# Router sums split around the expert counts, and two attention gates moved into the attention, in a three-layer kernel

## What was changed

In the routers the sums of the first weight set go between the two halves of the residual copy and the sums of the second behind the rank products, in place of idle products (3 to 0 in the first layer, 7 to 3 in the second); the first half of the residual copy no longer waits for the second half's tokens. Two memsets of DVE go from ahead of the logits to behind the selection. In the first layer the idle products at the start are gone. The last two element-wise passes of each state half, which add the two rotated parts, are gone: PE takes both parts, with twice as many products in `ssm_out`. `ssm_out` runs in halves between the gate tiles; gate tiles 2 and 3 are made as filler in the attention, stored by a copy, and their sigmoid is taken in place later.

```diff
+EARLY_GATES = (4, 5, 6, 7, 0, 1)
-STREAM = (["u", "q", "k", "v", "g0", "g1", "g2", "g3", "glu", "ps", ...
+STREAM = (["u", "q", "k", "v", "g2", "g3", "g0", "g1", "glu", "ps", ...
...
+            def residual_start(b):
                 pe.wait_ge(bank_free[b], before_moe[e][b])
                 mm(psum[:, b, :], (ident if e == "e1" else alpha_id)[:, :], x_sb[...], start=True, stop=False, ...)
...
             after(pe, "pool", "alpha_id")
             if e != "e1":
-                after(pe, "vec", e + "_tok")
-            for b in range(4): ...
+                after(pe, "vec", e + "_tok0")
+            for b in range(2):
+                residual_start(b)
+            if e != "e3":
+                after(pe, "pool", f"router{int(e[1]) + 1}")
+                open_bank(pe, e + "sums")
+                column_sums(0)
+            if e != "e1":
+                after(pe, "vec", e + "_tok")
+            for b in range(2, 4):
+                residual_start(b)
             if e == "e3":
                 idle_products(0, 5)
-            else:
-                ... both column sums ...
...count and rank...
-            idle_products(1, 3 if e == "e1" else 7)
-            for b in range(4, 8):
+            if e != "e3":
+                close_bank(column_sums(1), e + "sums")
+            idle_products(1, {"e1": 0, "e2": 3, "e3": 7}[e])
+            for b in (4, 7):
                 pe.wait_ge(bank_free[b], before_moe[e][b])
...
-        idle_products(7, 16)
         after(pe, "pool", "ident")
         for th in range(TH):
             after(pe, "vec", f"h_tok{th}")
             turn_to_T("hT", h_tok, which=(2 * th, 2 * th + 1))
-        idle_products(7, 3)
...
-        def ssm_out(q):
+        def ssm_out(q, halves=(0, 1)):
...
+                for n, src in enumerate((ws[:, half, :, :, :], rotated[half])):
+                    for c_ in range(2):
+                        for jj in range(4):
+                            last = mm(psum[...], c_cols[:, c_, 4 * q + jj, :], src[:, c_, jj, :],
+                                      start=(n == 0 and c_ == 0), stop=(n == 1 and c_ == 1))
...
-        gate(0); gate(1); ssm_in(2); ssm_out(1); gate(2); gate(3); ssm_in(3); gate(4); ssm_out(2)
-        gate(5); gate(6); gate(7); ssm_out(3)
+        gate(4); ssm_out(1, (0,)); ssm_in(2); gate(5); ssm_out(1, (1,)); gate(6); ssm_in(3); ssm_out(2, (0,))
+        gate(7); ssm_out(2, (1,)); gate(0); ssm_out(3, (0,)); gate(1); ssm_out(3, (1,))
...
         def glu_and_ssm():
-            for _ in range(4):
-                yield
+            yield from late_gate(2)
             pe.wait_ge(flag("gelu"), NQ)
             for n in range(2):
                 yield from to_T_steps(chunk(pe, "glu", 512), ...)
-            for _ in range(4 * (SIGMOID_AT + 2) - 12):
-                yield
+            yield from late_gate(3)
...
-        attention("at1", 8, ya, {SIGMOID_AT: glu_gates})
+        attention("at1", 8, ya, {SIGMOID_AT - 2: lambda: late_gate(2), SIGMOID_AT - 1: lambda: glu(0), SIGMOID_AT: sigmoids,
+                                 SIGMOID_AT + 2: lambda: late_gate(3)})
+        evacuated(ac, "gate", 3)
+        step(act(gates[:, 6:8, :], gates[:, 6:8, :], ACT.Sigmoid))
...
-                counted(tt(tmp, c_both, zs, ALU.mult))
-                n0 = counted(tt(w_[:, 0, :, :], s_t, zs[:, 1, :, :], ALU.mult))
-                n1 = counted(tt(w_[:, 1, :, :], s_t, zs[:, 0, :, :], ALU.mult))
-                ve.wait_ge(chain, n0)
-                counted(tt(w_[:, 0, :, :], tmp[:, 0, :, :], w_[:, 0, :, :], ALU.subtract))
-                ve.wait_ge(chain, n1)
-                step(tt(w_[:, 1, :, :], tmp[:, 1, :, :], w_[:, 1, :, :], ALU.add))
+                counted(stt(out=w_[:, 0, :, :], in0=zs[:, 1, :, :], scalar=-1.0, in1=s_t, op0=ALU.mult, op1=ALU.mult))
+                counted(tt(w_[:, 1, :, :], s_t, zs[:, 0, :, :], ALU.mult))
+                step(tt(rotated[half], c_both, zs, ALU.mult))
                 tell(f"ssm_state{2 * q + half}")
                 if half == 0:
+                    between()
...
-        ssm_skip(0)
-        ssm_states(1)
-        ssm_skip(1)
-        ssm_states(2) ...
+        for q in range(1, NQ):
+            ssm_states(q, lambda: ssm_skip(q - 1))
+        ssm_skip(NQ - 1)
```

More of the change, by code:

```diff
@@ L81 @@
 NVEC = _n
-STREAM = (["u", "q", "k", "v", "g0", "g1", "g2", "g3", "glu", "ps", "pa", "wo0", "wo1"],
+STREAM = (["u", "q", "k", "v", "g2", "g3", "g0", "g1", "glu", "ps", "pa", "wo0", "wo1"],
           ["c3", "c0", "c1", "c2", "w2o0", "w2o1"],
@@ L178, in _build @@
     PT_buf = sb("PT_buf", [P, 2, 2, T])
+    rotated = [a.rearrange("p (c j t) -> p c j t", c=2, j=4) for a in
+               (rows[:, 1, :], PT_buf[:, :, :, :].rearrange("p a b t -> p (a b t)"))]
     P_buf = rows[:, :, :].rearrange("p a (b t) -> p (a b) t", b=4)
@@ L331, in _build @@
         use2("u", n)
+    use(("gains",), 7)
     for q in range(NQ):
@@ L338, in _build @@
             use2(w, th)
-    use2("gains")
     use2("f")
@@ L346, in _build @@
     use2("F")
-    for n in range(2 * NQ):
+    for n in EARLY_GATES + (2,):
         use2("gate", n)
@@ L351, in _build @@
     use2("glu", 1)
+    use2("gate", 3)
     for n in range(4):
@@ L515, in _build @@
         + ["e3_sum", "ln32_var0", "x_final0", "x_final1", "x_final"],
-        "act": ["x_sq0", "x_rms0", "x_sq1", "x_rms1", "ssm_dt", "ssm_mag", "ssm_sin", "qk_rms", "f_ln", "x1_sq0", "x1_rms0", "x1_sq1", "x1_rms1", "e1_ge", "e1_p2", "x2_0", "x2_1"]
+        "act": ["x_sq0", "x_rms0", "x_sq1", "x_rms1", "ssm_dt", "ssm_mag", "ssm_sin", "qk_rms", "f_ln", "glu_sigmoid", "gate3_sigmoid", "x1_sq0", "x1_rms0", "x1_sq1", "x1_rms1", "e1_ge", "e1_p2", "x2_0", "x2_1"]
         + [f"conv_gate{n}" for n in range(MT)] + ["conv_std", "ln21_std0", "ln21_std1", "e2_ge", "e2_p2", "e2_hi", "e2_mid0", "e2_mid1", "ln22_std0", "x3_0", "ln22_std1", "x3_1",
                                                   "ln31_std0", "ln31_std1", "e3_ge", "e3_p2", "e3_hi", "e3_mid0", "e3_mid1", "ln32_std0", "ln32_squares1", "ln32_std1"],
-        "pool": ["no_sum", "ident", "c_zeros", "masks", "alpha_id", "powers_low", "tap_id", "router1", "router2", "router_done2", "router3", "tap_w", "spans", "router_done3"]}
+        "pool": ["ident", "c_zeros", "masks", "alpha_id", "no_sum", "powers_low", "tap_id", "router1", "router2", "router_done2", "router3", "tap_w", "spans", "router_done3"]}
     finished = {who: flag(who + "_finished") for who in milestones}
@@ L697, in step @@
             po.wait_ge(made, n[0])
-        step(po.memset(no_sum[:, :], 0.0))
-        finish(po, "pool", "no_sum")
         step(po.memset(ident[:, :], 0.0))
@@ L733, in _ @@
         finish(po, "pool", "alpha_id")
+        step(po.memset(no_sum[:, :], 0.0))
+        finish(po, "pool", "no_sum")
         after(po, "vec", "ssm_powers2")
@@ L964, in moe @@
             close_bank(last, e + "logits")
-            after(pe, "pool", "alpha_id")
-            if e != "e1":
-                after(pe, "vec", e + "_tok")
-            for b in range(4):
+            def residual_start(b):
                 pe.wait_ge(bank_free[b], before_moe[e][b])
@@ L972, in moe, with column_sums @@
                    start=True, stop=False, skip_group_check=True)
+            def column_sums(c):
+                w = (routers[int(e[1])], wr_shift)[c]
+                for k in range(KD):
+                    last = mm(psum[:, plan[(e + "sums",)][0], c * NR:(c + 1) * NR], ones[:, :], w[:, k, :],
+                              start=(k == 0), stop=(k == KD - 1))
+                return last
+            after(pe, "pool", "alpha_id")
+            if e != "e1":
[6 more added lines that the diff above has]
+                column_sums(0)
+            if e != "e1":
+                after(pe, "vec", e + "_tok")
+            for b in range(2, 4):
+                residual_start(b)
             if e == "e3":
                 idle_products(0, 5)
-            else:
[L976 to L981, removed]
             b = open_bank(pe, e + "count")
@@ L1021, in moe @@
             gather(0, 1)
+            for b in (5, 6):
+                pe.wait_ge(bank_free[b], before_moe[e][b])
             def memory_keys():
@@ L1240, in ssm_in @@
                         close_bank(last, "bu", q, 2 + jj)
-        def ssm_out(q):
-            b = open_bank(pe, "y", q)
-            for half in range(2):
+        def ssm_out(q, halves=(0, 1)):
+            b = open_bank(pe, "y", q) if 0 in halves else plan[("y", q)][0]
+            for half in halves:
                 after(pe, "vec", f"ssm_state{2 * q + half}")
[L1246 to L1249, removed]
+                for n, src in enumerate((ws[:, half, :, :, :], rotated[half])):
+                    for c_ in range(2):
+                        for jj in range(4):
+                            last = mm(psum[32 * jj:32 * jj + 32, b, half * HALF_T:(half + 1) * HALF_T], c_cols[:, c_, 4 * q + jj, :],
```

(70 more changed lines are left out.)

## The program it belongs to

```python
# first block
h = rmsnorm(x, norm_mix_g)
q, k, v, f, u_ssm, g_attn, g_ssm = split(h @ w_in)        # 512, 512, 512, 8, 512, 1024, 1024 columns
y_attn = forgetting_attention(norm(q), norm(k), v, f + b)  # 8 heads of 64, causal, queries in blocks of 128
# state-space mixer: per group, complex diagonal state
Bu = B_bar @ u;  state_t = A_bar * state_{t-1} + Bu_t
y = Re(C @ state) + D * u;  y = gelu(y);  y_ssm = y * sigmoid(y @ w_glu)
mixed = sigmoid(g_attn) * (y_attn @ w_proj_attn) + sigmoid(g_ssm) * (y_ssm @ w_proj_ssm)
x = x + mixed @ w_out
x = x + moe(rmsnorm(x, norm_ffn_g))
# second and third block: x = layer_norm(a * x + mix(x)); x = layer_norm(a * x + moe(x))

def moe(x):      # top group of 4, then top 2 of its 8 experts
    g_idx = argmax(x @ w_rg + b_rg);  e_sel = (x @ w_re + b_re)[g_idx]
    w = softmax(top2(e_sel)) * softmax(group logits)[g_idx]
    return sum over the two experts e of w_e * (silu(x @ w_gate[e]) * (x @ w_up[e])) @ w_down[e]
```

## The kernel as it stood

| | before |
|---|---|
| median of 3 runs | 1717.15 us |
| the profiled execution, its span | 1714.65 us, 1712.9 us |
| PE busy | 1601.9 us (94%) |
| DVE busy | 522.1 us (30%) |
| ScalarE (ACT) busy | 273.3 us (16%) |
| bandwidth in slices 4 to 8 of 42.8 us (from 128 us on) | 147, 166, 217, 410, 421 GB/s |
| bandwidth in slices 12 to 16 (from 471 us on) | 160, 34, 312, 422, 422 GB/s |

### One profiled run, no edit

The page is one execution under the profiler, slowest core; times in us unless marked ns, Lnnn a source line. Parts: engine busy times, 40 slices in busy tenths (PEclk is TensorE's granted clock), DMA queues, the critical chain, the costliest instruction groups (busy, mean ns, idle before and its releaser), DMA issues.

```text
span 1712.9 us, 30730 instructions
## 1 busy us (share of the span) xinstructions
PE 1601.9 (94%) x12513; PEld 800.3 (47%) x12518; DVE 522.1 (30%) x1178; ACT 273.3 (16%) x545; POOL 35.7 (2%) x78
## 2 busy tenths in 40 slices
PE   8998998977699999999999999999899999999997
PEld 5486765643367553434333333674434333333332
DVE  6986333111048452112121111414542111111113
ACT  2303111000035220101010100223211010001011
POOL 4000000010000000000000000000000000000000
PEclk9999999989899999999999999999999999999999
DMA  6323459999984089999999999831389999999996
GB/s 249 136 111 147 166 217 410 421 421 420 421 367 160 34 312 422 422 422 422 421 422 422 422 422 422 373 133 66 148 334 421 422 422 422 422 422 422 421 422 256
DMA packets 79527, 570.23 MB, mean 333 GB/s; under 512 B 8878, under 2 KB 12390, under 8 KB 14566
## 3 DMA queue, kind: packets, MB, share of 16 engines
q1 hardware_dynamic: 77750, 563.41, 80.1%
q10 hardware_dynamic: 1712, 5.92, 0.9%
HBM read 568.24 MB, written 1.05 MB: 332 GB/s over the span
## 4 chain that ended last, share of the span: by engine, by line
PE 63%; DMA 30%; DVE 3%; issue 2%; ACT 1%; SPq 1%; POOL 0%; DVEq 0%; PEldq 0%; POOLq 0%; ACTq 0%
DMA space<-in_e_up 30%; PE psum L1092 20%; PE psum L1131 8%; PE psum L897 5%; PE psum L834 5%; PE psum L842 4%; PE psum L1144 4%; PE psum L1014 3%; PE psum L1456 2%; PE psum L1416 1%; PE psum L1001 1%; PE psum L886 1%; PE psum L1467 1%; PE psum L1356 1%; PE psum L1222 1%
## 5 line engine op out<-in xcount | busy, mean ns | idle before, releaser
L1092 PE MATMUL psum<-space 128*32 (+1 forms) x5056 | 524.1, 566 | 53.0 <-DMA space<-in_e_up 49.0
L1092 PEld LDWEIGHTS psum<-space 128*32 128x32 f32 x5056 | 168.4, 113 | 394.7 <-issue 386.7
L1131 PE MATMUL psum<-space 128*32 128x512 f32 (+1 forms) x2304 | 257.1, 597 | 6.3 <-DMA space<-in_e_down 6.3
L2151 DVE TENSOR_TENSOR space<-space,psum 128x512 f32<-128x512 f32 (+1 forms) x40 | 25.4, 635 | 581.6 <-PE psum L1092 581.6
L1144 PE MATMUL psum<-space 128*128 128x512 f32 x320 | 150.4, 613 | 0.0
L1131 PEld LDWEIGHTS psum<-space 128*32 128x32 f32 x2304 | 71.7, 110 | 162.5 <-issue 162.5
L834 PE MATMUL psum<-xT,space 128*128 128x256 f32 x448 | 98.5, 380 | 3.0 <-ACT xT L1520 1.0
L1144 PEld LDWEIGHTS psum<-space 128*128 128x128 f32 x320 | 54.2, 189 | 96.6 <-issue 71.8
L2158 DVE COPY space<-psum 128x512 f32<-128x512 f32 x40 | 27.7, 691 | 231.6 <-PE psum L1131 231.6
L834 PEld LDWEIGHTS psum<-xT,space 128*128 128x128 f32 x448 | 84.6, 190 | 15.9 <-issue 4.6
L1014 PE MATMUL psum<-space,xT 128*128 128x128 bf16 x1024 | 89.4, 219 | 0.0
(11 more groups left out here) (399 smaller groups left out, 1411.4 us busy)
## 6 DMA issues: line engine op xcount, KB each, us to landing
space<-in_e_up SPq DMA_DIRECT2D x160, 1024.0 KB, 20.2
space<-in_e_down SPq DMA_DIRECT2D x160, 1024.0 KB, 20.4
space<-in_e_gate SPq DMA_DIRECT2D x156, 1024.0 KB, 21.1
space<-in_stream SPq DMA_DIRECT2D x25, 2048.0 KB, 15.4
rows<-in_rows ACTq DMA_DIRECT2D x9, 512.0 KB, 8.8
rows<-in_e_gate SPq DMA_DIRECT2D x4, 1024.0 KB, 25.9
space<-in_stream SPq DMA_DIRECT2D x3, 1024.0 KB, 9.6
x_sb<-in_x SPq DMA_DIRECT2D x2, 512.0 KB, 4.0
```

Source lines behind the costliest of these rows:

```text
L1092: last = mm(psum[r, 5 + g, 0:FW], xg[:, u, k, r], w, start=(k == 0), stop=(k == KD - 1))
L1131: last = mm(psum[r, (4, 7)[half], :], hT[:, f, r], w, start=(f == 0), stop=(f == F - 1))
```

## A guess before measuring

PE was taken to set the first layer's pace, with DVE's state recurrence close behind. Gains of 6 (first layer), 1 (start), 3.5 (second router) and 0.8 us (other routers) gave about 11 us, so 1706 us, range 1699 to 1714.

## Measured

Change in run time: -1.2%.

The changed kernel takes 1694.69 us (median of 4 runs, 1693.03 to 1700.12), against 1716.2 us for the kernel before beside it. The ratio is 0.988, 95% interval 0.9854 to 0.9907, so it is faster by 21.5 us; the forecast was 1706.

What follows compares the result with a forecast made beforehand.

Steps and rivals of the forecast that it cites:

- 6 were forecast: First layer: the attention starts some 13 us earlier and grows by 7, so its end comes 6 us earlier.
- The mechanism: First attention: PE, busy only 10.6 of 15 us at clock 0.75, takes in 14 us of gates below full price.
- I had allowed 7 us: First attention: idle time and clock give back 7 us of the 14 us of gates, so it grows by 7.
- The start of the attention: First layer: some 13 us earlier, with two gate tiles (14 us) taken out ahead of it and DVE able to follow.
- The step that failed most: Third layer: only its router was counted, with a gain of 0.3 us.
- The start of the kernel: Transposes start up to 3 us earlier without products of zeros, but the first projection runs on a colder engine; 1 us kept.
- The second router: Second layer: the count no longer waits behind the column sums; 3.5 us, which go on to the first gather and should last.
- The first router: First layer: 0.5 us gain counted, since the weight transfers seem to run without a gap there.

## Afterwards

### Why the prediction was wrong

The direction was right, the size was not: forecast 11 us and at best 18, measured 21.5. The traces put 11.8 us before the end of the first attention, 3.2 us in the second router and 5.8 us in the third layer's residual and router. Of the 10 us that the forecast missed, 5.5 are the third layer's, and about 2.4 each are the start of the kernel and the first attention.

**The main cause of the gain is the first layer, and there the two gate tiles in the attention together with the shorter recurrence on DVE.** From the first gate tile to the end of the attention the kernel takes 104.0 us instead of 112.4: 8.4 of the 21.5 us, where 6 were forecast. The mechanism was forecast rightly. Before, PE waited in the attention for DVE and ScalarE and lost clock (busy 41.3 of 46.5 us, clock 0.85), and 14 us of gates put there cost 4.8 us (busy 50.5 of 51.3 us, clock 1.00); I had allowed 7 us. The start of the attention was forecast 13 us earlier, not counting the start of the kernel; the stretch from the first gate tile to it is 13.2 us shorter. Putting back either part undoes the gain. With the two tiles put back ahead of the attention the same 104.0 us became 113.4, and the kernel took 1705.0 us instead of 1694.7. With DVE's two adding passes put back PE waited 11.1 us for DVE, the attention started 9.5 us later, the 104.0 us became 116.2 and the kernel took 1706.4 us. The new order of the gate tiles, with the state products in halves between them, was not put back alone, so its share is not known.

**The step that failed most was the third layer, priced at 0.3 us; it gave 5.8.** The sum has a term for its router and none for DVE's wait for the layer norm's rows, which the change moves from ahead of the residual add to behind it. In the trace of before it was there to be read: DVE stood 12.55 us before the residual add, and what ended that was the transfer of the rows, issued only after the attention. With that one wait put back the third layer's stretch from the last output products to the first gather went from 24.9 to 32.4 us, and the kernel took 1700.9 us; the kernel before took 30.7 us there, so a part of these 7.5 us is that run's lower clock (0.82, before 0.91). Of the 5.8 us, 3.1 are the wait (the transposes start 18.5 us earlier than before, when the shift so far is 15.4), and 1.8 the clock behind it: PE had stood idle for 2.96 us, the clock from 1215 to 1218 us was 0.58, and the transposes and the twelve output products took 1.80 and 6.34 us, against 1.04 and 5.32 now at a clock of 1.00. The remaining 0.9 us lie behind the logits and need the residual copy's earlier start: with the routers' order alone put back, the time from the last logits to the first gather was 14.7 us as before, instead of 13.7, although two memsets stayed out of DVE's path.

**The start of the kernel was mis-sized.** I kept 1 us, since the first projection would run slowly without the products of zeros. It took 14.05 us with and without them, and began 3.2 us earlier; with the products alone put back, 2.6 us of that were lost again at the end of the attention. A slow first projection does occur: in one of the five profiled runs without those products it took 15.93 us. The granted clock reads 1.00 in that stretch, so its cause was not shown.

**The second router was right**: 3.5 us forecast, 3.2 measured, and passed on in full by the transfers. With the router order alone put back the first expert product came 4.2 us later and the kernel took 1699.7 us. The first router, forecast at 0.5 us, lost 1.1 us in the profiled runs, at a lower clock (0.82 from 229 to 248 us, before 0.91 from 240 to 259 us), and the loss was gone by the second layer. The same code took 16.4 to 26.3 us there in other runs, so what the new order is worth in it stays open.

The single losses add to more than 21.5 us: by the medians 6.2 us with the wait for the rows put back, 10.3 with the gate tiles, 11.7 with the adding passes, 5.4 with the products at the start and 5.0 with the router order. The gates and the recurrence are one gain that either can undo, and the clock of the routers differed between the runs. For the three of 5 to 6 us the interval of the ratio overlaps that of the changed kernel; there the verdict is that of the stages in the trace, not of the totals.

### What to carry to other kernels

Price every wait that a diff moves, however small the line: ask when the thing waited for is issued, and look in the waits for an engine that stands before it. Filler belongs where the engine stands and its clock falls, and can cost less than its length there (here 4.8 us for 14); but take it out of a stretch only as far as the next engine in that stretch can follow. In a stretch with two engines in balance, undoing either half can undo the whole, as it did here.

### What the runs showed of the hardware

TensorE's granted clock fell to the lower of its two levels in a router in which PE was never idle. Windows view of the first router, with the products of zeros at the start put back (first line) and with the two gate tiles put back (second line); the third number from the end is the granted clock:

```profile
240.00:246.00 6.00, 6.00 (x21) 4.45 (x20) 1.69 (x9) 0.41 (x2) 0.00 (x0) 0.50 1.01 425
240.00:256.00 16.00, 15.97 (x121) 13.91 (x119) 9.93 (x42) 5.39 (x11) 0.00 (x0) 1.00 0.94 379
```

These kernels and the changed one have the same router code. From its transposes to the first expert product it took 16.4 us with the gates put back (clock 1.00), 19.7 in the changed kernel (0.82) and 26.3 us with the start put back (1.00 from 231 to 234 us, then 0.50 from 240 to 252 us), PE being busy all through in each. Eight residual products took 3.68 us at a clock of 1.00 in the changed kernel's third layer, and 7.5 us, in two groups of four, in the first router with the start put back. The changed kernel's own runs spread from 1693.0 to 1700.1 us; the mean clock was 0.985 in its two fastest and 0.981 in its slowest. That the routers' clock makes the spread was not shown.

The Trainium skill (TensorE: Matmul & The Clock Gate, Part 1) says that the array runs at 1.2 or 2.4 GHz by its recent activity, and that the monitor's period does not restart with the kernel, so that the point of the switch differs from run to run. The two levels agree with the clocks of 0.50 and 1.00 here; that the spread of 16.4 to 26.3 us comes from that period, no run shows. The page gives an idle PE as what brings the lower level; this router reached it with PE busy 6.00 of 6.00 us.
